# Norm factors of the linear attention's outputs: from VectorE to GpSimd

**Profile.** How to read it: one execution, slowest core, us unless ns; L and a number is a source line. 1 busy time by engine, 2 the same in 40 slices (tenths; PEclk the granted TensorE clock), 3 DMA queues, 4 the chain that set the end, 5 groups by cost and what they waited for, 6 DMA issues and landing times.

```text
span 1833.5 us, 17088 instructions
## 1 busy us (share of the span) xinstructions
PE 1579.0 (86%) x6653; PEld 882.0 (48%) x6653; DVE 491.1 (27%) x1446; ACT 305.1 (17%) x695; POOL 110.2 (6%) x176
## 2 busy tenths in 40 slices
PE   3999799998899999978999998789999755877781
PEld 3555455444455544455555445545554353443540
DVE  4207890203510032432101342540110320111013
ACT  3016001211210011133100012540000201101100
POOL 5000000002100000000000101000000010000003
PEclk9898799999899999988999999999999857998986
DMA  9960022011342425124114131001233317999995
GB/s 256 215 194 1 24 57 58 0 46 46 97 130 61 137 88 187 46 92 180 47 49 137 48 119 39 8 0 46 69 124 131 138 56 283 423 421 422 422 421 200
DMA packets 131252, 253.06 MB, mean 138 GB/s; under 512 B 9840, under 2 KB 87664, under 8 KB 116848
## 3 DMA queue, kind: packets, MB, share of 16 engines
q1 hardware_dynamic: 114352, 183.03, 28.0%
q0 software_dynamic: 16832, 69.12, 11.7%
HBM read 214.21 MB, written 37.91 MB: 138 GB/s over the span
## 4 chain that ended last, share of the span: by engine, by line
PE 71%; DMA 12%; DVE 8%; issue 3%; ACT 3%; POOL 1%; SPq 1%; DVEq 0%; ACTq 0%; POOLq 0%
PE ps L610 20%; PE ps L551 9%; PE ps L563 9%; PE ps L573 9%; DMA arena<-slot_rows 9%; PE ps L552 2%; PE ps L574 2%; PE ps L564 2%; PE ps L1068 2%; DVE work_all L1501 2%; PE ps L1047 1%; PE ps L959 1%; PE ps L816 1%; PE ps L1013 1%; PE ps L839 1%
## 5 line engine op out<-in xcount | busy, mean ns | idle before, releaser
L610 PE MATMUL ps<-bulk 128*128 128x512 f32 x848 | 372.4, 596 | 4.5 <-issue 4.5
L610 PEld LDWEIGHTS ps<-bulk 128*128 128x128 f32 x848 | 159.8, 191 | 196.4 <-issue 196.4
L551 PE MATMUL ps<-bulk 128*128 128x512 f32 x384 | 198.6, 599 | 0.8 <-DVE work_all L1521 0.8
L563 PE MATMUL ps<-bulk 128*128 128x512 f32 x384 | 196.7, 594 | 2.7 <-DMA bulk<-in_w_in 2.7
L573 PE MATMUL ps<-arena,bulk 128*128 128x512 f32 x384 | 196.7, 594 | 1.8 <-DVE arena L1559 1.8
L1047 PE MATMUL ps<-bulk,arena 128*64 128x256 f32 x1024 | 116.3, 386 | 6.5 <-DMA bulk<-in_w_exp_gate 5.7
L552 PEld LDWEIGHTS ps<-bulk 128*128 128x128 f32 x384 | 73.5, 192 | 92.9 <-issue 92.9
L574 PEld LDWEIGHTS ps<-arena,bulk 128*128 128x128 f32 x384 | 73.0, 190 | 91.8 <-issue 91.8
L564 PEld LDWEIGHTS ps<-bulk 128*128 128x128 f32 x384 | 73.0, 190 | 91.8 <-issue 91.8
L1047 PEld LDWEIGHTS ps<-bulk,arena 128*64 128x64 f32 x1024 | 82.4, 139 | 46.2 <-issue 19.6
L1068 PE MATMUL ps<-bulk,arena 128*64 128x512 f32 x256 | 74.3, 734 | 10.9 <-ACT arena L1414 10.9
(11 more groups left out here) (338 smaller groups left out, 1609.0 us busy)
## 6 DMA issues: line engine op xcount, KB each, us to landing
bulk<-in_w_exp_gate SPq DMA_DIRECT2D x32, 1024.0 KB, 22.5
bulk<-in_w_exp_up SPq DMA_DIRECT2D x32, 1024.0 KB, 24.6
bulk<-in_w_exp_down SPq DMA_DIRECT2D x32, 1024.0 KB, 22.7
bulk<-in_w_in SPq DMA_DIRECT2D x48, 512.0 KB, 5.2
bulk<-in_w_in SPq DMA_DIRECT2D x7, 2048.0 KB, 10.7
slot_rows<-arena POOLq DMA_DIRECT2D x1, 13056.0 KB, 68.0
bulk<-in_w_mem_kv SPq DMA_DIRECT2D x4, 2048.0 KB, 9.5
arena<-slot_rows SPq DMA_DIRECT2D x16, 512.0 KB, 25.9
```

The lines of the kernel that those rows point to most:

```text
L551: mm(ps[b][:, 0:TP], tw[s][:, k, :], hT[:, k, 0:TP], start=k == 0, stop=k == KD - 1)
L563: mm(ps[4 * q + 1][:, 0:TP], tw[2 * q][:, k, :], hT[:, k, 0:TP], start=k == 0, stop=k == KD - 1)
L610: last = mm(ps[4 + n % 2][:, :], lhs[:, k, tok:tok + P], ring[f % 2][:, k, :], start=k == 0, stop=k == KD - 1)
```

**Starting point.**

| what | value |
|---|---|
| median of 3 runs | 1832.24 us (1831.55 to 1833.49) |
| the profiled execution: its own time | 1835.15 us |
| the profiled execution: its span | 1833.5 us |
| busy: TensorE, VectorE, ScalarE, GpSimd | 86%, 27%, 17%, 6% of the span |
| chain that ended last: TensorE, DMA, VectorE, GpSimd | 71%, 12%, 8%, 1% of the span |
| one `norms` on VectorE (12 linked steps), third tile | 478.32 to about 480.75 us |
| the `normed_o` that follows it on ScalarE (4 instructions) | 480.75 us, 1.57 us long |
| GpSimd's work for the fourth tile in `decayed_k` | 466.42 to 469.64 us |

**Task.**

```python
def rmsnorm(x, g):
    xf = x.astype(jnp.float32)
    y = xf * lax.rsqrt(jnp.mean(xf * xf, axis=-1, keepdims=True) + EPS)
    return (y * g).astype(x.dtype)
...
    o_g, s_new = gla_chunked(qg, kg, vg, log_a, s0, chunk)
    o_g = rmsnorm(o_g, gla_out_norm_g).reshape(B, T, H_G * DV_G) * jax.nn.silu(g_out)
```

**Change tried.**

`norms` moves from VectorE's program to GpSimd's. There it has 14 operations on 128 x 4 elements, each waiting for the one before (1 + 1 + 3 x 4; VectorE had 1 + 2 + 3 x 3, with operations of two steps that are split here). The halving of the bit pattern is a multiplication by -0.5 in place of a shift. GpSimd takes `norms(n - 1)` ahead of `decayed_k(n + 1)`.

```diff
+        norm_step, NSTEP, NS = ciT_full, 8, 14
...
-            def norms(n):
-
-                dve.wait_ge(oss_ok, n + 1)
-                rstd(rso[:, 0:HG], sso[:, 0:HG], DV)
-                dve.sem_inc(rso_ok, 1)
-
             dve.wait_ge(pool_step, 2)
             decayed_q(0)
             masked(0)
             for n in range(NT):
                 if n:
-                    norms(n - 1)
                     updated(n)
...
             gla_gated(NT - 2)
-            norms(NT - 1)
             gla_gated(NT - 1)
...
+            def norms(n):
+
+                pool.wait_ge(oss_ok, n + 1)
+                x, y, w = sso[:, 0:HG], rso[:, 0:HG], newton[:, 0:HG]
+                step = [NS * n]
+
+                def then(ins):
+                    step[0] += 1
+                    ins.then_inc(norm_step, 1)
+                    pool.wait_ge(norm_step, NSTEP + step[0])
+
+                then(g.tensor_scalar(x, x, 1.0 / DV, EPS, ALU.mult, ALU.add))
+                then(g.tensor_scalar(y.bitcast(I32), x.bitcast(I32), -0.5, float(0x5f3759df), ALU.mult, ALU.add))
+                for _ in range(3):
+                    then(g.tensor_tensor(w, y, y, ALU.mult))
+                    then(g.tensor_tensor(w, w, x, ALU.mult))
+                    then(g.tensor_scalar(w, w, -0.5, 1.5, ALU.mult, ALU.add))
+                    then(g.tensor_tensor(y, w, y, ALU.mult))
+                pool.sem_inc(rso_ok, 1)
+
             states_in(0)
             decayed_k(0)
             states_in(1)
+            decayed_k(1)
             for n in range(1, NT):
-                decayed_k(n)
+                norms(n - 1)
+                if n + 1 < NT:
+                    decayed_k(n + 1)
+            norms(NT - 1)
```

**Outcome.** New time over old: 0.9948, so faster.

The changed kernel took 1824.87 us (median of 5 runs, 1821.38 to 1826.48) against 1833.49 us for the kernel before, run beside it (5 runs, 1831.55 to 1835.23): a ratio of 0.9948 with a 95% interval of 0.9933 to 0.9964. That is 8.6 us by the medians; the forecast was 1825.4 us. The profiled execution took 1821.38 us, its span is 1819.7 us.

The account below looks back on a forecast made before the run. Between about 434 and 510 us no engine is full; a chain of waits through TensorE, VectorE's state updates and the norms bounds it. Gains of 5.4 us idle time and 1.4 us slow stretches give 1825.4 us, range 1822.0 to 1829.6.

Parts of the forecast that it names:

- the idle time ahead of the outputs: TensorE's waits before the outputs of tiles two to four: all vanish, 1.66 + 1.89 + 1.89 = 5.4 us, moving the end equally.
- GpSimd's steps: Norm factors on GpSimd: 0.27 us a step, 3.8 us for fourteen; scaling ends near 479.0 us, before TensorE's arrival at 480.53.
- the danger that was named: GpSimd steps cost 0.7 us, fourteen 9.8; outputs 2.4 us later in three tiles, kernel near 1839 us; slower by over 0.2%: 0.09.
- The clock's term: TensorE's pairs slow from 0.67 to 1.22 us mid-tile; if that vanishes, two tiles gain about 1.5 us each; half counted, 1.4.
- beside the chain: The fifth tile's gain lies beside the chain through the last state update to the stores, weight load and first merge product.

**Why the prediction was right.**

**The step that carried it: the idle time ahead of the outputs ends.** TensorE stood idle 1.66 us before the second tile's outputs and 1.89 us before the third's and the fourth's, because ScalarE had not yet emptied the PSUM banks, for want of factors that VectorE took last in each tile. The forecast was that all 5.4 us go. In the changed kernel the outputs follow the state update without a gap. This is the main cause of the outcome, and it was shown by undoing it: with the factors still on GpSimd but held back until they came when they used to, the kernel took 1833.5 us, next to 1835.1 us for the kernel before (in the one trace a fall of the clock came back with it, in one tile of two); with the factors early it took 1824.9 and 1825.9 us. With the factors held back and two extra matmuls in the gap, which kept the clock at 1.00 in the outputs, it still took 1833.7 us, 7.8 us more than the changed kernel beside it by the medians and 4.9 us more in the traces: that is the price of the late outputs with nearly the same clock.

**GpSimd's steps are slower, and hidden.** The forecast reckoned 0.27 us a step and 3.8 us in all. The trace has 0.28 us from one step to the next and 3.8 us for fourteen, where VectorE needed 2.4 us for twelve. The Trainium skill, on the page GPSIMD Engine Reference (4.1 Engine selection), sends elementwise work to VectorE and calls GpSimd about twice as slow for operations with two inputs. The trace agrees on the direction but not on the size at 128 x 4 (199 ns for one two-input step on GpSimd, 162 ns on VectorE, 1.2 times), and not on the choice: ScalarE is done with the scaling 1.5 us before TensorE needs the banks, and the danger that was named, steps of 0.7 us, did not come.

**On VectorE the earlier place did not pay, and VectorE's relief is little of the gain.** With the same twelve steps taken earlier on VectorE, in the one earlier place that was tried, the kernel took 1837.2 us, 2.1 us more than before by the medians, at the edge of the noise: the steps then delay the sample-state updates, and TensorE waits 2.3 us for those ahead of the state update. With VectorE relieved but the factors late, the medians show a gain of 1.6 us, and the interval reaches down to none.

**The clock's term was counted half, and that its size came out near was luck.** The forecast left open whether the slow stretches in the outputs of two tiles, about 1.5 us each, would go with the idle time, and counted 1.4 us (half of the two would be 1.5). They did go, and whole: the outputs took 4.65 us each in place of 6.4, 3.5 us in all. But TensorE then waited 3.4 us for the merge's first weights, where it had waited 2.7 before, and the first products ran partly at 1.2 GHz: the granted clock over their first six microseconds was 0.72 and 0.55 in the two traces of the changed kernel, 1.00 in the kernel before. The merge's first part took 13.2 and 14.2 us in place of 11.5. So 1.7 to 2.7 us of the 3.5 came back, and 0.8 to 1.8 us were left; the forecast had no such loss in it. Filling the idle time of the kernel before with two matmuls a tile, which lifted the clock in the outputs and let them begin as late as before, moved the end by 0.8 us, within its interval of no change. The Trainium skill, on the page TensorE: Matmul & The Clock Gate (HAM oscillation — how this bites in real kernels), describes waits between short bursts after which the clock has to be won again each time. The traces agree in part: 0.73 after idle time in the outputs of the kernel before, 1.00 without it, 0.55 after the wait for the weights; but one tile of the kernel with the factors held back had 1.00 after 2.06 us of idle time.

What came back went with the wait ahead of the merge, not with the clock that had been kept in the outputs. In all eight traces the merge's first products ran at 1.00 after the three shortest waits (1.75, 1.75 and 2.73 us) and at 0.55 to 0.74 over six microseconds after the five longest (2.81 to 3.49 us); 2.73 and 2.81 us lie too close together to read a limit from. With four extra matmuls a tile the outputs kept the full clock, and the merge still began at 1.00, after 1.75 us. In the changed kernel the wait is longer because TensorE is through with the fifth tile earlier against the load of the weights, 4.2 us after the load was issued in place of 6.1: the idle time of 1.9 us ahead of that tile's outputs went too, and, as the forecast said, beside the chain. That the longer wait is the cause is read from these traces; no run changed it alone.

**One term was not foreseen.** Moving the fifth tile's steps into GpSimd's program also put them ahead of the store of the final prompt state. Rows of GpSimd and of SyncE's queue, kernel before:

```profile
499.81 0.79 POOL L1986 DMA_DIRECT2D out_state_p<-arena  x1 [13.22 <-DVE arena L1598]
500.65 0.96 SPq L412 DMA_DIRECT2D bulk<-in_w_in  x1
```

and the changed kernel:

```profile
490.01 0.97 SPq L413 DMA_DIRECT2D bulk<-in_w_in  x1
...
499.30 0.82 POOL L2003 DMA_DIRECT2D out_state_p<-arena  x1 [0.62 <-POOL st L1990]
```

Before, the 512 KB store and the weight load went out together, and the load took 8.74 us; now the store goes out after the load has landed, and the load took 7.43 us. In the other traces it goes the same way: 8.63 us where the store was issued 0.2 us ahead of the load, 7.76 where it was issued 0.6 us behind it, 7.41 and 7.43 where it came after the landing. These 1.2 to 1.3 us lie on the chain. That the store is the cause is read from these traces; it was not tried alone. It cannot carry the gain: with the factors held back on GpSimd the store also went out after the load, and the kernel took 1833.5 us.

**The sum.** From the end of the first tile's outputs to the merge's second kind of product, the first trace of the changed kernel is 8.8 us shorter than that of the kernel before and the second 7.9: 5.4 from the idle time, 3.5 from the outputs, 1.3 from the weight load, less 1.7 to 2.7 at the merge's start, 8.5 and 7.5 by these terms. The forecast of 6.8 us fell short of the 8.6 and 9.6 us of the medians. That the forecast time, 1825.4 us, still lies within 0.6 us of the measured 1824.9 is in part luck: it was counted down from 1832.2 us, and the kernel before took 1833.5 when it ran beside the changed one. How the last microsecond or two divide between these terms and chance in the rest of the kernel stays open: the code from the merge's second kind of product on, which is the same in all kernels, differed by up to 10 us from trace to trace.

**What to carry to other kernels.**

Ask of a short chain of small steps not how fast an engine does it but when the engine comes to it: an in-order engine with work of its own takes a ready input late, and a slower, free engine can begin at once. Measure the slack first, from when the input is ready to when the consumer's consumer arrives; a slower engine costs nothing as long as it fits. What is won from a fallen clock may be lost again at the next wait, so price it at the end of the kernel, not in the stretch, and look for the waits that an earlier finish makes longer.

**What the runs showed of the hardware that was not expected.**

In these traces a float32 matmul of 128x512 stands as two instructions, each about 0.43 us of the chain at a granted clock of 1.00: four matmuls took 3.60 us and two 1.88 us from the first start to the last end.

Nearly the same idle time (2.06 and 2.07 us) ahead of the same matmuls in one trace was followed by a granted clock of 1.00 in one tile and 0.73 in the next.
